# GpSimd makes the decay differences, the first tables and the neighbourhood turns come early, wide and narrow attention units are mixed, and eight unread products stand ahead of the first own scores

### Which function is being tuned?

```python
# 1. bidirectional gated linear attention (GLA), 4 heads
b = jnp.cumsum(gi, axis=2)
diff = b[:, :, :, None, :] - b[:, :, None, :, :]
decay = jnp.exp(jnp.where(mask, diff, -jnp.inf))
a = jnp.einsum('bhik,bhjk,bhijk->bhij', qi, ki, decay)
o = jnp.einsum('bhij,bhjv->bhiv', a, vi) + jnp.einsum('bhik,bhkv->bhiv', qi * jnp.exp(b), s)
...
# 2. neighbourhood attention, 4 heads: a latent query sees its window (with bias) and all context keys,
#    a context query sees the context keys alone
s = jnp.concatenate([s_win.reshape(B, H, rows, GRID_W, n_win), s_ctx], axis=-1)
p = jax.nn.softmax(s, axis=-1).astype(v.dtype)
...
# 3. differential attention, 4 heads: latent queries see context and latent keys, context queries the context's
return jnp.einsum('bhqk,bkhe->bqhe', (a1 - lam * a2).astype(v.dtype), v)
```

### Which lines change?

In GLA, differences of all units but the first are made by GpSimd, in one loop that starts when both scans are done. VectorE makes those of unit 0 right after the scans, ahead of the remainders, and units 0 and 1 are scored and copied before the states are made; the turns of the weighted keys go to the banks of the states. The turns of the neighbourhood keys and queries are made in the GLA stage, in its banks, and ScalarE copies them into the part of `Y` that the differential stage fills later; the neighbourhood stage reads them there and has no turns of its own. Eight products whose result nothing reads stand on TensorE ahead of the first own scores. In the neighbourhood and differential stages a narrow unit follows every second wide one. The steps that give each unit its index for statistics follow that order.

```diff
+        def nat_bank(c):
+            return banks[:, 2 * c:2 * c + 2].rearrange("p b n -> p (b n)")
+
+        def differences(eng, i, last):
+            n, grp = items[i]
+            t = tiles[n]
+            for lv, s in enumerate(LEVEL_GROUPS[grp]):
+                for d in range(2):
+                    b = B[:, d, t, 1 - d:P + 1 - d].rearrange("p (n a s) -> p n a s", a=2, s=s)
+                    border = b[:, :, 0:1, s - 1:s] if d == 0 else b[:, :, 1:2, 0:1]
+                    ins = eng.tensor_tensor(halves(F[:, i % BUFS, d, lv], s, 4 * P * (1 - 2 * d)), b,
+                                            stretch(bcast(border[:, :, 0], 2, 2), s), ALU.subtract)
+            ins.then_inc(last, 1)
...
                 nc.gpsimd.memset(Q[:], 0.0).then_inc(zeroed, 1)
+                pool.wait_ge(scans, 2)
+                for i in range(1, len(items)):
+                    if i >= BUFS:
+                        pool.wait_ge(scs, i - BUFS + 1)
+                    differences(nc.gpsimd, i, subs)
...
+                for x, c0 in enumerate((NK, NQ)):
+                    for c in range(2):
+                        if x == 0:
+                            pe.wait_ge(lows, c + 1)
+                        else:
+                            pe.wait_ge(nat_ev, c + 1)
+                        for t in range(t0 if x else 0, NT):
+                            mm = nc.tensor.transpose(nat_bank(c)[:, t * P:(t + 1) * P], PR[:, t, c0 + c * P:c0 + (c + 1) * P], m.ident)
+                        mm.then_inc(turned_nat, 1)
...
+                pe.wait_ge(gts, 2)
+                for _ in range(8):
+                    nc.tensor.matmul(own[:, 1], m.ident, PR[:, 0, 0:512], start=True, stop=True)
                 own_scores(0)
                 scores(0)
+                for b, turn in enumerate(turns):
+                    if b == 0:
+                        pe.wait_ge(evk, 2)
+                        pe.wait_ge(evq, 2)
+                    if b == 2:
+                        pe.wait_ge(kn, 1)
+                    for i, (d, n) in enumerate(turn):
+                        t = orders[d][n]
+                        pe.wait_ge(kw, d + 1)
+                        src = (g if d == 0 else e)[:, d, t * P:(t + 1) * P]
+                        mm = nc.tensor.transpose(banks[:, 6 + b % 2, i * P:(i + 1) * P], src, m.ident)
+                    mm.then_inc(kwtr, 1)
+                own_scores(1)
+                scores(1)
+                pe.wait_ge(cleared, 2)
+                for i, (d, n) in enumerate(steps):
+                    t = orders[d][n]
+                    if i >= 2:
+                        pe.wait_ge(us, i - 1)
+                    for h, rows in enumerate(head_rows):
+                        mm = nc.tensor.matmul(banks[rows, 6 + i % 2, 64 * h:64 * h + 64], KN[:, d, n, rows],
+                                              PR[:, t, GV + 64 * h:GV + 64 * h + 64], start=True, stop=True)
+                    mm.then_inc(upd, 1)
                 pe.wait_ge(us, len(steps))
                 pe.wait_ge(qw, 2)
                 for i, (n, grp) in enumerate(items):
-                    if i + 1 < len(items):
+                    if i and i + 1 < len(items):
                         scores(i + 1)
-                    if grp == 0 and n + 1 < T:
+                    if n and grp == 0 and n + 1 < T:
                         own_scores(n + 1)
                     if grp == 1:
...
+                def nat_copy(x, c):
+                    first = t0 if x else 0
+                    act.wait_ge(turned_nat, 2 * x + c + 1)
+                    nc.scalar.activation(Y[:, first:NT, 512 + 256 * x + c * P:512 + 256 * x + (c + 1) * P],
+                                         nat_bank(c)[:, first * P:TOK].rearrange("p (t n) -> p t n", n=P), ACT.Copy,
+                                         scale=-(64 ** -0.5) if x else 1.0).then_inc(nat_ev, 1)
+
+                for x in range(2):
+                    for c in range(2):
+                        nat_copy(x, c)
+                own_queries(0)
                 decay(0)
-                own_queries(0)
+                act.wait_ge(args, 1)
+                nc.scalar.activation(g[:, 0], a[:, 0], ACT.Exp, scale=1.0 / TAU).then_inc(exits, 1)
+                act.wait_ge(scans, 2)
+                nc.scalar.activation(by_tile(e[:, 1]), B[:, 1, :, 0:P], ACT.Exp, scale=1.0 / TAU).then_inc(exits, 1)
+                copy_own(0)
                 decay(1)
+                for d in range(2):
+                    nc.scalar.activation(tot[:, d], B[:, d, :, P], ACT.Exp, scale=1.0 / TAU).then_inc(tots, 1)
+                for b in range(3):
+                    turned(b)
+                own_queries(1)
+                decay(2)
+                nc.scalar.activation(by_tile(e[:, 0]), B[:, 0, :, 1:P + 1], ACT.Exp, scale=1.0 / TAU).then_inc(entries, 1)
...
-                cumulate(0)
-                remainders(0)
-                cumulate(1)
-                dve.wait_ge(evk, 2)
-                weighted_keys(0)
-                dve.wait_ge(scans, 2)
-                run(differences(0))
-                weighted_keys(1)
-                remainders(1)
-                run(differences(1))
-                weighted_queries(0)
-                for i in range(4):
-                    state(i)
-                table(0)
-                for i in range(4, 8):
-                    state(i)
-                run(differences(2))
-                table(1)
-                for i in range(8, len(steps)):
-                    state(i)
-                weighted_queries(1)
-                dve.wait_ge(loaded, 16)
-                for i, (n, grp) in enumerate(items):
-                    into = A[:, n % 2]
+                def copies(i):
+                    n, grp = items[i]
                     dve.wait_ge(scs, i + 1)
                     if grp == 0:
                         dve.wait_ge(own_copied, n + 1)
-                    later = differences(i + 3) if i + 3 < len(items) else iter(())
                     for lv in range(len(LEVEL_GROUPS[grp])):
                         if lv or grp:
                             dve.wait_ge(cps, copies_by[i] + lv)
-                        nc.vector.copy_predicated(into, bcast(masks[:, 4 * grp + lv], 1, HEADS), sc[:, :, lv * P:(lv + 1) * P]).then_inc(cps, 1)
-                        next(later, None)
-                    run(later)
+                        nc.vector.copy_predicated(A[:, n % 2], bcast(masks[:, 4 * grp + lv], 1, HEADS), sc[:, :, lv * P:(lv + 1) * P]).then_inc(cps, 1)
...
+                cumulate(0)
+                cumulate(1)
+                dve.wait_ge(scans, 2)
+                differences(nc.vector, 0, first_subs)
+                remainders(0)
+                remainders(1)
+                dve.wait_ge(evk, 2)
+                dve.wait_ge(evq, 2)
+                table(0)
+                weighted_keys(0)
+                weighted_keys(1)
+                table(1)
+                dve.wait_ge(loaded, 16)
+                copies(0)
+                table(2)
+                copies(1)
+                table(3)
+                dve.wait_ge(kn, 3)
+                for b in range(2):
+                    nc.vector.memset(banks[:, 6 + b, 0:256], 0.0).then_inc(cleared, 1)
+                for i in range(len(steps)):
+                    state(i)
+                for d in range(2):
+                    weighted_queries(d)
+                for i in range(2, len(items)):
+                    copies(i)
                     if i + 2 < len(items):
                         table(i + 2)
 
 
+def mingled(long, short):
+
+    out = []
+    for i, x in enumerate(long):
+        out.append(x)
+        if i % 2 and i // 2 < len(short):
+            out.append(short[i // 2])
+    return out
...
-    pairs = [(t, c) for t in range(tq, NT) for c in range(2)]
+    pairs = mingled([(t, c) for t in range(CT, NT) for c in range(2)], [(t, c) for t in range(tq, CT) for c in range(2)])
...
-                for c in range(2):
-                    for t in range(NT):
-                        mm = nc.tensor.transpose(S[:, c, t * P:(t + 1) * P], PR[:, t, NK + c * P:NK + (c + 1) * P], m.ident)
-                    mm.then_inc(kprep, 1)
-                    for t in range(tq, NT):
-                        mm = nc.tensor.transpose(turned_queries(c)[:, (t - tq) * P:(t - tq + 1) * P],
-                                                 PR[:, t, NQ + c * P:NQ + (c + 1) * P], m.ident)
-                    mm.then_inc(qprep, 1)
-                pe.wait_ge(evk, 2)
-                pe.wait_ge(evq, 2)
...
-                            mm = nc.tensor.matmul(S[:, j, a:b], QT[rows, c, t * P:(t + 1) * P], KT[rows, c, a:b], start=True, stop=True)
...
+                            mm = nc.tensor.matmul(S[:, j, a:b].rearrange("p (t n) -> p t n", n=P), Y[rows, t, 768 + c * P:768 + (c + 1) * P],
+                                                  Y[rows, a // P:b // P, 512 + c * P:512 + (c + 1) * P], start=True, stop=True)
...
```

(58 more changed lines are left out.)

### What does the profiler show before the change?

One profiled execution on the slowest core, in us unless ns is written; L12 is line 12 of the kernel. 1 busy time (PEld: TensorE's weight loads), 2 busy tenths in 40 slices (PEclk: granted clock), 3 DMA queues, 4 the chain that ended last, 5 costly groups with the idle time before them and its releaser, 6 DMA issues. The chain is left out here.

```text
span 4601.6 us, 35255 instructions
## 1 busy us (share of the span) xinstructions
PE 2205.5 (48%) x11617; PEld 1061.5 (23%) x11617; DVE 2623.7 (57%) x5995; ACT 440.0 (10%) x915; POOL 2532.1 (55%) x2656
## 2 busy tenths in 40 slices
PE   7996889443043052051157286789615115025024
PEld 3433656210010010010015253366401001001001
DVE  2116468963964955946845800546983783872940
ACT  1004541100000000000000000343100000000000
POOL 1100202777767767777766663020577777767765
PEclk9997799767577586586578698789757557568568
DMA  6840032999999999999999998102799999999998
GB/s 223 277 160 26 21 109 107 391 409 409 409 408 410 409 400 409 409 398 409 409 395 403 404 402 323 37 22 99 283 409 409 410 409 408 410 404 408 410 402 336
DMA packets 450771, 1494.08 MB, mean 325 GB/s; under 512 B 59507, under 2 KB 92231, under 8 KB 443935
## 3 DMA queue, kind: packets, MB, share of 16 engines
q0 software_dynamic: 368640, 1342.34, 73.6%
q1 hardware_dynamic: 45800, 74.83, 4.8%
q10 hardware_dynamic: 36150, 74.65, 4.7%
HBM read 1475.51 MB, written 16.14 MB: 324 GB/s over the span
## 5 line engine op out<-in xcount | busy, mean ns | idle before, releaser
L1736 POOL DMA_INDIRECT experts_U<-in_peer_u_dram,experts_expert x768 | 726.9, 947 | 738.2 <-PE experts_acc L1955 465.2
L2282 DVE CUSTOM_DVE_ANT_0 experts_U<-experts_U,experts_acc 128x1024 f32<-128x1024 f32 x768 | 929.5, 1218 | 55.0 <-DMA experts_U<-in_peer_u_dram,experts_expert 27.2
L2282 DVE CUSTOM_DVE_ANT_0 experts_V<-experts_V,experts_acc 128x1024 f32<-128x1024 f32 x512 | 621.8, 1220 | 582.3 <-DMA experts_V<-in_peer_u_dram,experts_expert 563.2
L1743 POOL DMA_INDIRECT experts_V<-in_peer_v_dram,experts_turned x640 | 604.5, 945 | 269.7 <-issue 176.6
L1743 POOL DMA_INDIRECT experts_U<-in_peer_v_dram,experts_turned x640 | 607.8, 950 | 233.7 <-issue 165.6
L2098 PE MATMUL experts_pair<-small,experts_w 128*128 128x128 f32 x10 | 4.7, 475 | 1439.4 <-DVE experts_w L2241 1439.4
L2112 PE MATMUL experts_acc<-experts_U,experts_lent 128*32 128x512 f32 x2560 | 438.1, 818 | 364.6 <-DMA experts_U<-in_peer_v_dram,experts_turned 364.5
L1736 POOL DMA_INDIRECT experts_V<-in_peer_u_dram,experts_expert x512 | 485.5, 948 | 172.8 <-issue 110.8
L2112 PE MATMUL experts_acc<-experts_V,experts_lent 128*32 128x512 f32 x2560 | 421.5, 789 | 329.7 <-DMA experts_V<-in_peer_v_dram,experts_turned 329.6
L2098 PEld LDWEIGHTS experts_pair<-small,experts_w 128*128 128x128 f32 x10 | 1.8, 182 | 1442.0 <-DVE experts_w L2241 1442.0
L427 PE MATMUL proj_acc<-W,HT 128*128 128x512 f32 (+2 forms) x832 | 326.4, 547 | 3.6 <-DMA W<-in_w_in_dram 2.1
(11 more groups left out here) (272 smaller groups left out, 3050.0 us busy)
## 6 DMA issues: line engine op xcount, KB each, us to landing
proj_ada<-in_ada_w_dram ACTq DMA_DIRECT2D x40, 1024.0 KB, 5.3
W<-in_w_in_dram SPq DMA_DIRECT2D x9, 2048.0 KB, 11.0
experts_U<-in_peer_u_dram,experts_expert POOLq DMA_INDIRECT x768, 13.2
experts_QT<-in_w_in_dram ACTq DMA_DIRECT2D x12, 960.0 KB, 19.9
experts_V<-in_peer_v_dram,experts_turned POOLq DMA_INDIRECT x640, 12.9
experts_U<-in_peer_v_dram,experts_turned POOLq DMA_INDIRECT x640, 12.9
PR<-in_ada_w_dram SPq DMA_DIRECT2D x8, 1024.0 KB, 17.3
experts_U<-in_w_out_dram SPq DMA_DIRECT2D x4, 2048.0 KB, 11.5
```

The costliest lines, as they stand in the source:

```text
L1736: pool.indirect_dma_start(into, None, u_rows, bass.IndirectOffsetOnAxis(ap=s.expert[:, j % 2, k:k + 1], axis=0)).then_inc(done, 16)
L1743: pool.indirect_dma_start(into, None, v_rows, bass.IndirectOffsetOnAxis(ap=s.turned[:, j % 2, e:e + 1], axis=0)).then_inc(done, 16)
L2282: nc.vector.tensor_tensor_reduce(out=rows, in0=rows, in1=h_bank(), scale=1.0, scalar=0.0, op0=ALU.mult, op1=ALU.add, accum_out=s.dots[:, j ...
```

### How fast was the old version?

| | |
|---|---|
| time, median of 3 runs | 4602.48 us (4595.88 to 4605.02) |
| profiled execution, its own time | 4603.34 us |
| its span | 4601.6 us |
| busy: TensorE / VectorE / ScalarE / GpSimd | 2205.5 / 2623.7 / 440.0 / 2532.1 us |
| mean granted TensorE clock | 0.739 |

### What happened to the run time?

Change in run time: +0.16%.

The changed kernel takes 4608.52 us (median of 40 runs, 4599.86 to 4617.07) against 4601.76 us before (40 runs, 4591.73 to 4609.63). The ratio is 1.0016, 95% interval [1.0011, 1.0021]: slower by 0.16%, less than 0.2%. The profiled execution took 4602.62 us with a span of 4600.8 us, 6 us under the median of its kernel, so the traces are read by stages and the times by medians.

A forecast was written before the change was run, and what follows sets the result against it. Stages run one after another, with VectorE what the GLA loop waits on; savings of 8 + 5 + 5 + 4 + 6 + 6 = 34 us off 4602.5 us gave 4568 us, 8 times in 10 between 4553 and 4585 us.

The forecast's parts named there:

- the mixing: Differential stage, layer 0: eight narrow units, 20.2 us in a row, mixed among units keeping TensorE busy should save 6 us.
- The way to a slower kernel that the prediction named: GLA loop: GpSimd's differences over 0.7 us each, 10 us or more a tile, TensorE clock low, 4615 us; slower 0.04.
- Mixing the neighbourhood pairs: Neighbourhood stage, layer 0: four narrow pairs among wide ones cost 7 us; 6 us counted of the 10 us saved.
- The GLA loop: Differences moved from VectorE to GpSimd save 1.3 us a tile: 8 us in layer 0, 5 us in layer 1.
- the early start of two units and the eight unread products roughly cancel out: Start of the GLA stages: these two parts of the change together were given roughly no net effect.
- The turns: Between GLA and first neighbourhood scores: moved into idle TensorE time, they save 5 us in layer 0, 4 in layer 1.
- The wait for the bias: Start of the neighbourhood stage: first pair waits for its bias, loaded from the stage's start, reducing the turns' 9 us saving.
- its two mixing terms: Layer 0 only: 6 us saved by mixing neighbourhood pairs and 6 us by mixing differential units.

### Why was the prediction wrong?

The forecast was 4568 us, a gain of 34 us; measured were 4608.5 us against 4601.8 us before.

**The main cause is the mixed order of the differential units.** A unit is one head of one tile: a wide one has scores against 768 keys, a narrow one against 256. The forecast counted 6 us of gain for the mixing, by the argument that eight narrow units (20.2 us in a row at the start) would disappear among wide units that keep TensorE busy. With only this order put back, the changed kernel took 4592.1 us, 16.4 us less, and the differential stage of layer 0 104.4 us in place of 120.7 us. With the mixed orders alone on the kernel before, that kernel took 4615.9 us, 14.1 us more than it did. With the narrow units in a single block in the middle, the time was 4591.6 us. The traces agree on the stage: 120.7, 123.5 and 124.8 us in the three kernels that mix it, 104.4, 106.1 and 106.6 us in the three that have the narrow units first. So the term has the wrong sign, by about 22 us in all, and it alone turns a faster kernel into one that is a little slower. The way to a slower kernel that the prediction named, GpSimd's differences at over 0.7 us each, did not come about: they took 0.42 us each (5.84 us for 14).

**The step that failed** is that a unit's cost among others is its share of the busiest engine. A unit is also a chain: scores on TensorE, maxima on VectorE, exponentials on ScalarE, and the next unit's scores into the same banks. In the trace TensorE does its work in the order written: scores of the next unit, turns of this one, output of the one before. TensorE's timeline in the changed kernel, around one narrow unit (rows with 64x256 alone are its scores, x8 with 64x512 are wide scores, L1306 are the turns and L1292 the output):

```profile
572.51 0.70 PE L1279 MATMUL diff_S<-diff_KT,diff_QT 64*128 64x256 f32 x2 [0.63 <-ACT diff_E L1333]
573.39 0.70 PE L1279 MATMUL diff_S<-diff_KT,diff_QT 64*128 64x256 f32 x2 [0.19 <-ACT diff_E L1333]
574.90 0.88 PE L1306 MATMUL diff_tr<-small,diff_E 128*128 128x128 f32 x6 [0.81 <-DVE diff_E L1394]
575.61 1.50 PE L1292 MATMUL diff_O<-PR,diff_AT 128*128 128x128 f32 x12
577.04 1.56 PE L1279 MATMUL diff_S<-diff_KT,diff_QT 64*128 64x512 f32 x8
578.53 0.44 PE L1306 MATMUL diff_tr<-small,diff_E 128*128 128x128 f32 x2
578.81 1.50 PE L1292 MATMUL diff_O<-PR,diff_AT 128*128 128x128 f32 x12
580.73 2.44 PE L1279 MATMUL diff_S<-diff_KT,diff_QT 64*128 64x512 f32 x8 [0.42 <-ACT diff_E L1333]
...
587.47 1.37 PE L1306 MATMUL diff_tr<-small,diff_E 128*128 128x128 f32 x6 [0.81 <-DVE diff_E L1394]
588.63 2.69 PE L1292 MATMUL diff_O<-PR,diff_AT 128*128 128x128 f32 x12
```

The narrow scores take under 2 us, and then the turns and output of the wide units before them (574.90 to 577.04) stand ahead of the next wide scores, so VectorE idles 1.37 us for those. In between TensorE has nothing to do: it waits 0.42, 0.63, 0.19 and 0.81 us in each group, 2.05 us of 12.57 us. Two wide units at 4.34 us and a narrow one at 2.53 us in rows of their kind make 11.2 us. So each group loses 1.4 us, 11 us in eight groups. The stage as a whole loses 9 us at full clock (113.6 us mixed with the idle time filled, against 104.4 us with the order put back): from its first to its last maxima it is 11.5 us longer, its start is 2.3 us longer, and its end behind the last maxima is 4.7 us shorter, since it ends on a narrow unit. That this order on TensorE makes the loss is read from the trace; no run changed that order alone.

**The rest of its cost is TensorE's clock.** The last two rows above show the same turns and output as in the third and fourth, 1.37 us against 0.88 us and 2.69 us against 1.50 us: that is the half clock, 1.2 GHz (the granted clock from 588.0 to 591.0 us is 0.50). Where it fell, a group took 13.8 to 14.2 us and not 12.6 us. It fell behind five of the eight narrow units, though the idle times at all of them are alike. Before, in the row of wide units, TensorE was busy 65.97 of 69 us and the clock stayed at 1.00. With seven small unread products put into the idle time of each narrow unit, all groups took 12.5 or 12.6 us, the clock in the middle of the stage was 1.00, and the kernel took 4601.3 us, 7.3 us less than the changed kernel, with a stage of 113.6 us. The Trainium skill, "TensorE: Matmul & The Clock Gate", section "A second HAM failure mode: psum-queue depth-cycling", says that many small idle times of TensorE between groups of products can make the clock swing between its two levels; by that section, the trace agrees, with idle times of 0.81 us at the most in the group ahead of the fall.

**Mixing the neighbourhood pairs** was forecast at 6 us of gain and gave none. With the order of the pairs put back as well as that of the differential units, the kernel took 4588.2 us, 3.9 us less than with the differential order alone put back. The stage took 73.6 us in place of 77.4 us, but one of the other traces of the mixed stage has 73.7 us; in the kernel before, the two mixed orders lengthened it from 79.7 to 81.8 us. A cost of 2 to 4 us is near the limit of what the runs can tell, but the times leave no room for a gain of 6 us. That the reason is the same as in the differential stage is likely and not shown.

**The GLA loop** was forecast at 13 us of gain. The GLA stage of layer 0 took 93.0 us in place of 96.0 us (92.1 to 94.2 us in five traces of this code), that of layer 1 as long as before. The loop itself did most of what was forecast, 9 us: in layer 0, from the third unit's copies to the end of the last, it took 38.8 us (420.24 to 458.99) against 45.0 us before, and in layer 1 22.1 us against 25.0 us. GpSimd's 14 differences of a tile took 5.84 us, where 5.6 us were estimated. A second missed step was "the early start of two units and the eight unread products roughly cancel out". From the copy of the gates to the third unit's copies the changed kernel takes 47.1 us against 43.9 us before, though VectorE makes the differences of one unit there and no longer those of five (8.2 us before); the eight that it still makes take 3.12 us in place of 1.70 us. VectorE's timeline there:

```profile
390.34 3.12 DVE L667 TENSOR_TENSOR gla_F<-gla_B 128x128 f32<-128x128 f32 x8
393.38 2.22 DVE L931 TENSOR_TENSOR gla_a<-gla_B 128x768 f32<-128x768 f32 x2
397.05 1.33 DVE L950 TENSOR_TENSOR gla_F<-gla_F,gla_KQ 128x1024 f32<-128x1024 f32 x1 [1.45 <-ACT gla_F L836]
...
405.42 1.23 DVE L950 TENSOR_TENSOR gla_F<-gla_F,gla_KQ 128x1024 f32<-128x1024 f32 x1 [0.93 <-ACT gla_F L836]
...
411.20 0.87 DVE L959 SCALAR_TENSOR_TENSOR gla_S<-gla_S,gla_tot,gla_banks 128x256 f32<-128x256 f32 x2 [0.56 <-PE gla_banks L787]
...
417.04 0.95 DVE L942 TENSOR_TENSOR gla_QW<-gla_KQ,gla_g 128x768 f32<-128x768 f32 x1
420.24 3.02 DVE L970 COPY_PREDICATED gla_A<-gla_masks,gla_banks 128x512 f32<-128x512 uint8 x4 [2.25 <-PE gla_banks L745]
```

Where VectorE had been busy with breaks of 0.3 us at most from the first scan to the first copies, it now waits for decays, for the first state products, and 2.25 us for the third unit's scores, which TensorE may not begin before both weighted queries are there. In layer 1 the loop gains 2.9 us and the start loses 2.7 us. Without the eight unread products the kernel took 4608.6 us, so the products are not what it lost. Which of the other changes of the start costs it (the early copies of two units, the neighbourhood turns that now stand there, VectorE's slower differences) no run shows.

**The turns** were forecast at 5 and 4 us and gave about that or somewhat more. With the pairs in the order of before, the neighbourhood stage of layer 0 was 6.1 us shorter than in the kernel before; in layer 1, where nothing is mixed, it was 7.7 us shorter in the changed kernel and 2.9 us in the run with both orders put back, so one trace is good for a few us only. The wait for the bias that was to take some of it hardly came: in layer 0 the first pair's bias was added 0.04 us after its minima (468.72 and 468.76 us), and in layer 1 VectorE waited for a bias once, 0.61 us. This part, and that the loop of GLA gets shorter, were the right steps, though too large in sum: without the mixed orders the change is 13.6 us faster than the kernel before (4588.2 against 4601.8 us, ratio 0.9971), where the forecast without its two mixing terms is 22 us.

### What carries over to other kernels?

Before units of different size are mixed to fill a busy engine, write down each engine's order for one passage from large to small and back, and ask whose result the next unit waits for: here the order written puts the large unit's turns and output ahead of the scores of the small unit's successor, and the idle time comes once for each passage. If small units must stand among large ones, put them in one block, and in a compound change try the part with the least certain sign alone: here one reordered list hid a gain of 16 us.

### What did the runs show of the hardware?

- TensorE's clock fell behind short idle times. With TensorE idle 2.05 of 12.57 us, in pieces of 0.81 us at most, the granted clock fell to half behind five of eight narrow units; filling the gaps with products that nothing reads gave back 7.3 us of 4608.5 us.
- Such a fill placed elsewhere bought nothing that the times can tell: eight larger unread products near the start of GLA raised the clock in the 11 us after the scans from 0.61 to 1.00, and the kernel took 4608.5 us with them and 4608.6 us without.
- VectorE and GpSimd are both slower where both subtract out of SBUF at once. VectorE's first eight differences took 1.70 us before, with GpSimd idle, and 3.12 us beside GpSimd's, and GpSimd's first 14 took 6.92 us, but 5.84 us in the loop. The Trainium skill, "SBUF — State Buffer", section "SBUF: two separate sides", says that a VectorE operation with two SBUF inputs and a GpSimd operation that reads SBUF take turns at a shared pair of ports; the trace agrees in the direction, with 1.4 us for eight small operations.
